# Experts' tokens beyond 128: from blocks of 64 with split weights to blocks of 32 with raw weights

## What was changed

The further blocks hold 32 rows instead of 64. Such a small block uses the weights as they were loaded, in f32, and a stationary operand of 32 columns; its output columns are spread over the four groups of 32 partitions of one PSUM bank, a group for each quarter of the output columns. Its rows are gathered as quarter rows, 128 partitions of 256 numbers. Its gate and up products now stand behind the up product of the expert before, its down product between gate and up of its own expert; its transposed h is kept in memory and copied by ScalarE to where the down product reads it. The two down pieces of an expert get two places each in turn, loads are released by counts of small blocks done as well, and the rows of a full block are gathered for two experts ahead. The router's table has a column for each full and each small block; its one-hot product is padded to 256 columns, and the third factor of the one-hot moves from GpSimd to VectorE.

```diff
-XR = 64
+XR = 32
 NTHR = (T - P + XR - 1) // XR
-NBLK = NE + (2 * (T - P) + 2 * (XR - 1)) // XR + 1
+NSM = 2 * NTHR
+NCOL = NE + NSM + 2
...
-                mm = nc.tensor.matmul(ps[:, TB, 0:3 * NCOL], ohp[:, i, :], ohb[:, i].rearrange("p v b -> p (v b)"),
-                                      start=(i == 0), stop=(i == PAIRS - 1))
+                mm = nc.tensor.matmul(ps[:, TB, 0:WIDE], ohp[:, i, :], ohw[:, i, :], start=(i == 0), stop=(i == PAIRS - 1))
...
 # SyncE
+            def load(e, place, n):
+                first = start(sp, e - 1)
+                done = first + more(sp, e - 1)
+                for p in range(GU):
+                    sp.wait_ge(s_wl, (e - 1) * GU + p + 1)
+                    if p == 0:
+                        sp.wait_ge(z_u, done + 1)
+                    g.load_piece(sp, e, p)
+                for p in range(GU, PIECES):
+                    if n:
+                        sp.wait_ge(s_dl, (e - 2) * DW + p - GU + 1)
+                        sp.wait_ge(z_d, 2 * first + 1)
+                    g.load_piece(sp, e, p, p + place * DW)
...
 # TensorE
-            def hidden_split(e, b):
...
+            def hidden_small(e):
+                def do(i, s):
...
+                    for p, bank, done in ((0, DN, z_g), (2, DN + 1, z_u)):
+                        for k in range(DK):
+                            a, half = k // 2, k % 2
+                            lhs = xT_s[:, a % 2, (2 * half + a // 2) * XR:(2 * half + a // 2 + 1) * XR]
+                            at = (k % (DK // 2)) * FF
+                            for q in range(Q4):
+                                mm = nc.tensor.matmul(ps[q * XR:(q + 1) * XR, bank, 0:P], lhs,
+                                                      raw[:, p + k // (DK // 2), at + q * P:at + (q + 1) * P],
+                                                      start=(k == 0), stop=(k == DK - 1))
+                        mm.then_inc(done, 1)
+                    turn_small(s + 1)
+                    pe.wait_ge(z_h, s + 2)
+                    nc.tensor.transpose(ps[:, HT, 0:P], h_s[:], g.ident[:]).then_inc(z_ht, 1)
...
+            def down_small(q, j):
+                def do(i, s):
...
+                    pe.wait_ge(z_hd, s + 1)
+                    for half in range(2):
+                        pe.wait_ge(z_o, 2 * s + 1 + half)
+                        for k in range(FK):
+                            lhs = hT_s[:, k * XR:(k + 1) * XR]
+                            for c in range(Q4):
+                                at = (k % 2) * D + c * W4 + half * P
+                                mm = nc.tensor.matmul(ps[c * XR:(c + 1) * XR, X + half, 0:P], lhs,
+                                                      raw[:, GU + q * DW + k // 2, at:at + P], ...)
+                        mm.then_inc(z_d, 1)
...
+            def body(e, q, j):
+                first, n = start(pe, e), more(pe, e)
...
+                gate(e)
...
+                smalls(pe, first, n, down_small(q, j))
+                up(e, first + n)          # the transposes of the next full block's rows follow in it
+                if not is_(e, LAST):
+                    ahead = more(pe, e + 1)
+                    smalls(pe, first + n, ahead, hidden_small(e + 1))
+                if not is_(e, 0):
+                    down(e - 1)
+                pe.wait_ge(z_hc, done + 1)
+                turn_h(e)
...
 # ScalarE
+                smalls(act, first, n, down_small(first + n))
+                silu(e)
...
+                high(e + 1, 0)
+                high(e + 1, 1)
+                turned(e + 1)
+                high(e + 1, 2)
+                high(e + 1, 3)
+                smalls(act, first + n, ahead, silu_small)
...
+                down_parts(e, q, j)
+                h_high(e)
...
 # VectorE
+            def hidden_small(i, s):
+                dve.wait_ge(z_sg, s + 1)
+                dve.wait_ge(z_u, s + 2)
+                nc.vector.tensor_tensor(h_s[:], sg_s[:], ps[:, DN + 1, 0:P], ALU.mult).then_inc(z_h, 1)
+                copy_xT(s + 1)
+                dve.wait_ge(z_ht, s + 1)
+                nc.vector.tensor_copy(hT_a[:, bass.ds(i, 1), :], ps[:, HT, 0:P // 2].unsqueeze(1))
+                nc.vector.tensor_copy(hT_b[:, bass.ds(i, 1), :], ps[:, HT, P // 2:P].unsqueeze(1)).then_inc(z_hc, 1)
...
+                low(e + 1, 0)
+                low(e + 1, 1)
+                gated(e)
+                turned(e + 1)
+                low(e + 1, 2)
+                low(e + 1, 3)
+                smalls(dve, first + n, ahead, hidden_small)
+                down_parts(e, q)
+                h_low(e)
```

More of the change, by code:

```diff
@@ L3649, in vector @@
             nc.vector.tensor_copy(m.more[:], nbk[:])
-            ch.done(nc.vector.scalar_tensor_tensor(low[:], mid(nbk[:], NE), 1.0, low[:], ALU.add, ALU.mult))
+            ch.done(tt(low[:], mid(nbk[:], NE), low[:], ALU.mult))
             ch.done(nc.vector.tensor_reduce(ends[:], low[:], AX, ALU.add))
-            ch.done(nc.vector.scalar_tensor_tensor(base[:], ends[:], -1.0, nbk[:], ALU.add, ALU.subtract))
+            ch.done(tt(base[:], ends[:], nbk[:], ALU.subtract))
             nc.vector.tensor_copy(m.start[:], base[:])
-            ts(m.behind[:], base[:], -1.0, 0.0, ALU.add, ALU.max)
-            ch.done(nc.vector.scalar_tensor_tensor(ends[:], base[:], float(BASE // MORE), nbk[:], ALU.mult, ALU.add))
-            ch.done(ts(ends[:], ends[:], float(MORE), None, ALU.mult))
+            ch.done(nc.vector.scalar_tensor_tensor(ends[:], base[:], float(COL), eidx[:], ALU.mult, ALU.add))
             ch.done(tt(pos[:], ps[:, PR, 0:NT * NE].rearrange("p (c e) -> p c e", e=NE), mid(ends[:], NT), ALU.add))
@@ L3668, in vector @@
             ch.done(nc.vector.tensor_copy(field[:], field_i[:]))
[L3669 to L3674, removed]
@@ L3675, in vector @@
-            ch.done(tt(inl[:], inl[:], in_64, ALU.mult))
-            tt(inl[:], inl[:], half[:], ALU.add).then_inc(s_inl, 1)
-            nc.vector.scalar_tensor_tensor(blk[:], blk[:], float(BASE // MORE), first_at, ALU.mult, ALU.add)
+            in_32, in_main, of_32, first_small, expert_at = (field[:, i] for i in range(5))
+            edge = float(P - XR)
+            nc.vector.scalar_tensor_tensor(half[:], of_32, edge, in_main, ALU.is_le, ALU.mult)
+            ts(past[:], of_32, -edge, 0.0, ALU.add, ALU.max)
@@ new lines, in vector @@
+            nc.vector.scalar_tensor_tensor(main[:], of_32, edge, expert_at, ALU.is_le, ALU.mult)
+            ts(small[:], of_32, edge, None, ALU.is_gt)
+            ch.done(nc.vector.tensor_copy(wth[:], wt_all))
+            nc.vector.scalar_tensor_tensor(blk[:], past[:], float(COL // XR), first_small, ALU.mult, ALU.add).then_inc(s_v, 1)
+            ch.n += 1
+            tt(inl[:], half[:], in_32, ALU.add).then_inc(s_inl, 1)
+            dve.wait_ge(s_v, ch.n)
+            nc.vector.scalar_tensor_tensor(blk[:], blk[:], float(COL * (NE - 1)), small[:], ALU.add, ALU.mult).then_inc(s_v, 1)
@@ L3687, in vector @@
             tt(ohp[:, NT:PAIRS], last(inl[:, NT:PAIRS], P), mid(lane[:], NT), ALU.is_equal).then_inc(s_oh, 1)
             dve.wait_ge(s_tb, 1)
[L3689 to L3692, removed]
+            nc.vector.tensor_scalar(m.tab[:], ps[:, TB, 0:NE + 1], spare[:, 0:1], None, ALU.add)
@@ L3694, in router_programs @@
+            ch.done(nc.vector.tensor_copy(m.tw[:, 1:NE + 1], ps[:, TB, NCOL:NCOL + NE]))
+            tt(m.tw[:, 1:NE + 1], m.tw[:, 1:NE + 1], ps[:, TB, 2 * NCOL:2 * NCOL + NE], ALU.add)
+            nc.vector.tensor_scalar(m.row[:], ps[:, TB, 0:NE], spare[:, 0:1], None, ALU.add)
         return Programs(sync, gpsimd, tensor, scalar, vector, s_mm, s_st=None, sems=None)
@@ L3749, in place_pieces, with load_piece @@
     rows = d["w_expert_down"][0].rearrange("e (k p) n -> e p k n", p=P)
[L3750 to L3754, removed]
+    g.pieces = g.big[:, 0:PLACES * PC].rearrange("p (q n) -> p q n", n=PC)
+    g.s_piece = [g.sem(f"e_piece_loaded{i}") for i in range(PLACES)]
+    def load_piece(sp, e, p, place=None):
+        half, q = p % 2, p if place is None else place
         src = (pairs[p // 2] if p < GU else rows)[e][:, 2 * half:2 * half + 2, :]
-        sp.dma_start(g.pieces[:, p, :].rearrange("p (k n) -> p k n", k=2), src).then_inc(g.s_piece[p], 16)
+        sp.dma_start(g.pieces[:, q, :].rearrange("p (k n) -> p k n", k=2), src).then_inc(g.s_piece[q], 16)
     g.load_piece = load_piece
 FAR = 65536.0
+TABLE_BANK = 5
+SMALL_X_AT = 17536
+SMALL_XT_AT = 18816
+SMALL_SILU_AT = 19968
 def stage_experts(g, m):
@@ L3806, in stage_experts @@
         to_p, to_s = (g.sb("e_" + n, [P, 1], U32, ctx=ctx) for n in ("before_to_prompt", "before_to_sample"))
+        idx_z, rows_z = (g.sb("e_small_" + n, [P, 1], U32, ctx=ctx) for n in ("idx", "rows"))
+        quarter, spare = (g.sb("e_small_" + n, [P, 1], ctx=ctx) for n in ("quarter", "spare"))
         row_l, row_b, far_b, tw_l, tw_b, both = (g.sb("e_" + n, [P, 1], ctx=ctx) for n in (
@@ L3831, in stage_experts @@
```

(224 more changed lines are left out.)

376 lines of the change are left out of this document (160 added, 216 removed).

## The computation

```python
def hier_moe(x, w_rg, b_rg, w_re, b_re, w_eg, w_eu, w_ed):   # x: 1056 rows of 1024
    ...                          # top-1 group of 4, then top-2 of the 4 experts in it; weights wts
    h = silu(xb @ w_eg[e]) * (xb @ w_eu[e])    # per expert e: 1024 -> 512, twice
    out = h @ w_ed[e]                          # 512 -> 1024
    y[token] += out * wts
    ...
x = x + hier_moe(rmsnorm(x, norm_ffn), ...)    # then a final rmsnorm
```

## Baseline

| what | value |
| --- | --- |
| time, median of 3 runs | 1990.14 us |
| the profiled execution: its own time, and its span | 1989.6 us, 1987.4 us |
| TensorE busy, share of the span | 1912.9 us, 96% |
| VectorE, ScalarE, GpSimd busy | 1016.1, 754.2, 405.4 us |
| DMA, whole span | 324.33 MB, 163 GB/s |
| the experts' stage in the trace | from about 1555 us to the end |
| full-width gate and up products in it | 17 blocks (272 matmuls of line 4037, 16 a block) |
| half-width ones (blocks of 64) | 6 blocks (96 matmuls of line 4064, 16 a block) |

### Profiler output for the unedited kernel

The page is one execution under the profiler, slowest core; times in us unless marked ns, Lnnn a source line. Parts: engine busy times, 40 slices in busy tenths (PEclk is TensorE's granted clock), DMA queues, the critical chain, the costliest instruction groups (busy, mean ns, idle before and its releaser), DMA issues. The chain is left out here.

```text
span 1987.4 us, 32334 instructions
## 1 busy us (share of the span) xinstructions
PE 1912.9 (96%) x11976; PEld 1719.8 (87%) x11977; DVE 1016.1 (51%) x1221; ACT 754.2 (38%) x1105; POOL 405.4 (20%) x513
## 2 busy tenths in 40 slices
PE   7999999999999999999999999999999799999995
PEld 5888999999999999889998799888788788887884
DVE  4314355553556565546114431445544666786785
ACT  4322122222244444523112232433321455775674
POOL 2000100000255545541111000000100221332224
PEclk9999999999999999999999999999999899999998
DMA  6122233333343444498434121446125387998997
GB/s 208 61 92 66 75 86 95 85 86 111 89 129 113 142 119 129 143 316 284 147 105 152 53 75 32 159 170 254 35 94 221 120 270 242 373 382 306 317 315 276
DMA packets 224593, 324.33 MB, mean 163 GB/s; under 512 B 15149, under 2 KB 158029, under 8 KB 224449
## 3 DMA queue, kind: packets, MB, share of 16 engines
q1 hardware_dynamic: 189924, 271.96, 40.1%
q0 software_dynamic: 7344, 25.38, 5.0%
q10 hardware_dynamic: 27232, 25.66, 3.7%
HBM read 250.97 MB, written 73.28 MB: 163 GB/s over the span
## 5 line engine op out<-in xcount | busy, mean ns | idle before, releaser
L4158 ACT ACTIVATE e_w_high<-big 128x2048 fp32r<-128x2048 f32 x94 | 175.5, 1909 | 32.9 <-PEq L3704 20.7
L286 PE MATMUL psum<-hT_high,t_w_high 128*128 128x352 f32 x528 | 171.2, 324 | 0.0
L288 PE MATMUL psum<-hT_high,t_w_low 128*128 128x352 f32 x528 | 170.2, 322 | 0.0
L287 PE MATMUL psum<-hT_low,t_w_high 128*128 128x352 f32 x528 | 170.2, 322 | 0.0
L4299 DVE TENSOR_TENSOR e_w_low<-big,e_w_high 128x2048 fp32r<-128x2048 f32 x64 | 143.8, 2287 | 36.0 <-ACT e_w_high L4158 30.1
L286 PE MATMUL psum<-hT_high,scan_w_high 128*128 128x352 f32 x384 | 131.3, 342 | 0.0
L288 PE MATMUL psum<-hT_high,scan_w_low 128*128 128x352 f32 x384 | 124.5, 324 | 0.0
L287 PE MATMUL psum<-hT_low,scan_w_high 128*128 128x352 f32 x384 | 123.8, 322 | 0.0
L4037 PE MATMUL psum<-e_w_high,e_xT 128*128 128x512 f32 x272 | 107.4, 395 | 3.0 <-DVE e_xT L4295 3.0
L4039 PE MATMUL psum<-e_w_high,e_xT 128*128 128x512 f32 x272 | 106.1, 390 | 0.0
L4038 PE MATMUL psum<-e_w_low,e_xT 128*128 128x512 f32 x272 | 106.0, 390 | 0.0
(11 more groups left out here) (623 smaller groups left out, 4971.4 us busy)
## 6 DMA issues: line engine op xcount, KB each, us to landing
big<-in_w_expert_gate SPq DMA_DIRECT2D x32, 1024.0 KB, 7.7
big<-in_w_expert_up SPq DMA_DIRECT2D x32, 1024.0 KB, 9.5
big<-in_w_expert_down SPq DMA_DIRECT2D x32, 1024.0 KB, 12.4
t_w<-in_w_in SPq DMA_DIRECT2D x24, 512.0 KB, 4.7
m_gates<-gate_scr SPq DMA_DIRECT2D x22, 528.0 KB, 4.5
x_scr<-t_conv_out ACTq DMA_DIRECT2D x20, 512.0 KB, 4.6
gate_scr<-s_gate_tanh ACTq DMA_DIRECT2D x16, 528.0 KB, 3.3
scan_w<-in_w_gate SPq DMA_DIRECT2D x16, 512.0 KB, 4.1
```

The costliest lines, as they stand in the source:

```text
L286: nc.tensor.matmul(out, ah, w_h, start=start, stop=False)
L287: nc.tensor.matmul(out, ah, w_l, start=False, stop=False)
L288: return nc.tensor.matmul(out, al, w_h, start=False, stop=stop)
L4158: return nc.scalar.activation(dst, src, ACT.Copy)
```

## On the chip

Change in run time: +2.1%.

The changed kernel took 2031.16 us (median of four runs, 2030.26 to 2035.43) against 1990.16 us for the kernel before: a ratio of 1.0209, 95% interval 1.0196 to 1.0222. It is slower by 2.1%, or 41 us. The profiled execution's span grew from 1987.4 to 2029.2 us.

What follows compares the result with a forecast made beforehand. TensorE was taken to bound the experts' stage. First small blocks save 33 us, second ones give back about 13, DMA queues and down's second places a little: about 20 us less, 1969 us, range 1947 to 1988 us.

Steps and rivals of the forecast that it cites:

- That TensorE bounds the stage: Experts' stage: TensorE is busy almost throughout, and an expert's beat is the sum of its matmuls.
- The price of the products: Small block's matmuls in four overlapping column groups: 4.6 us for gate and up, 2.3 us for down.
- A first small block, 9.9 us, saving 4.4 us at six experts: An expert's first small block: products, 0.5 us transposes, 2.4 us waiting for h on VectorE; replaces a 14.3 us block.
- A second block, about 9 us: A second small block at one expert costs about 9 us more.
- One or two second blocks: Of seven experts with further rows, one or two should exceed 32, so about 13 us goes back.
- Expert 0, saving 7 us: Expert 0's block of 64, at full width, put at about 17 us; its small block saves about 7.
- The router: Router: its wider one-hot costs about what its product saves.
- The rival that the prediction named: Nearly all seven experts need two small blocks, about 19 us against 14.3; near 2018 us; slower overall had chance 0.14.
- the DMA queues: Queues at 9 tenths in several late slices take a little of the gain where experts without further blocks follow each other.

## Looking back

### Why the prediction was wrong

The main cause of the slowdown of 41 us (1990 to 2031 us) is the second small block of experts 0, 2 and 3, which the cut from 64 to 32 rows creates. With these three blocks left out (their rows too) the kernel took 1988.9 us, a ratio of 1.0004 to the kernel before. Each costs about 13.6 us, almost as much as the whole block of 64 that it was split off from (14.3 us), though its matmuls take 5.7 us.

The forecast was 20 us less: 33 us gained by seven experts' first small blocks, 13 us given back by one or two second ones. The measured counterparts are nothing gained and 41 us given back. So of the 61 us between forecast and result, 33 lie in the first blocks and 28 in the second ones. (Below, the stage is timed by the SiLUs of the experts' full blocks on ScalarE, one for each expert.)

**That TensorE bounds the stage** was true before, and ceased to be. The prediction added up TensorE's durations and one wait. After the change TensorE was busy for 19 us less and the kernel took 41 us longer: the time lies in chains through ScalarE, VectorE and GpSimd, each of which works in the order of its program. The other steps rest on this one.

**The price of the products** was right in kind, and a little high: 3.70 us for gate and up and 1.96 us for down were measured, 4.6 and 2.3 forecast. The column groups do overlap.

**A first small block, 9.9 us, saving 4.4 us at six experts.** (The terms themselves add up to 9.8.) It cost 11.9 us at expert 10, and experts 9, 10 and 12 together saved 8.2 us in place of 13.2. The forecast had the right wait, for h behind the four low parts on VectorE, at 2.4 us; it was 3.65 us at expert 10 (the quicker products, 3.70 in place of 4.6 us, would explain 0.9 of that), 5.0 us at expert 12 and 9.0 us at expert 1. That 9.0 is mostly the second block's doing: with two places for a small block's output it was 3.67 us. The sum had no term for the clock. TensorE started the next product at the lower of its two, 1.2 GHz: the view of 4 us around the end of the wait at expert 10 and the one behind it show a granted clock of 0.61 and 0.97 (third column from the end; 1.00 is 2.4 GHz),

```profile
1858.00:1862.00 4.00, 3.80 (x10) 2.92 (x11) 0.83 (x4) 0.00 (x0) 2.23 (x3) 0.61 1.02 417
1862.00:1866.00 4.00, 4.00 (x20) 3.24 (x20) 0.00 (x0) 0.00 (x0) 0.00 (x0) 0.97 1.03 410
```

and eight or nine matmuls of 512 columns started every 0.43 us instead of 0.23, an estimated 1.7 us. With h moved ahead of two of the four parts the kernel took 2010.8 us, 18 us less, and expert 10's block cost 6.7 us.

**A second block, about 9 us.** 13.6 us were measured, and the sum had no term for the reason. The second block's output had to wait until the first one's had been added into memory; ScalarE stood still for 8.35, 7.79 and 7.75 us, with the SiLU of the full block and the next weights' high parts behind it. With two places for that output the kernel took 2017.1 us, 13 us less.

**One or two second blocks.** There were three. With three, the forecast's own terms still give 33 - 27 = 6 us faster, so the count alone does not turn the sign.

**Expert 0, saving 7 us.** Nothing was saved. Up to expert 1's SiLU, where the forecast had about 11 us saved with expert 1's share, the kernel was 17.2 us later, and with the second blocks left out still 0.8 us. Expert 0's steps show one wait after another: TensorE 4.7 us for the gathered rows and 2.6 and 2.5 us for the copies of h, ScalarE 8.35 us for the addition. That other experts' products are missing there to fill these waits is the likely reason; no run changed expert 0 alone. The router is not the reason: its part was forecast to cost nothing, and expert 0's gate product starts 0.6 us later than before.

**GpSimd** had no term at all. It gathers, adds, and waits for the end of each addition before its next gather, and small blocks give it both an addition and a gather more. That shows as waits of TensorE for rows at experts with no small block at all, 5 us at expert 14. It has a part in the missing gain too: with the second blocks left out, the stretches without small blocks were 12.9 us longer than before the change, and with h moved ahead as well 21.9 us; there TensorE waited 11.5 us for expert 5's rows, which GpSimd gathered only after an addition had ended. With both other waits removed the kernel with all its rows took 2004.4 us; letting GpSimd issue the gathers ahead of its wait as well took it to 1990.5 us, the time before the change.

So removing three waits gives the loss of 41 us back: 13 and 18 us for the first two, each taken away alone, 26 us for both, and 14 us more for the third. A gain in the whole time showed only where no second small block ran and h came first: 1973.3 us, with the second blocks' rows left out.

The rival that the prediction named, two small blocks at nearly all seven experts at 19 us each and 2018 us, had the right mechanism in part; three experts at 26 us for two were enough for 2031 us. The prediction also had the DMA queues take a share of the gain in the late slices. That is not what held the kernel: their share was 4 or 5 tenths in the slices where most was lost. At expert 9 TensorE did wait 6.6 us for loaded weights, but the interval before that expert's SiLU, 39.0 us before the change, was still 6.0 us shorter after it.

The Trainium skill's page "TensorEngine Tiling (Array Packing)", section "PSUM Bottleneck", warns that tiling speeds up TensorE but not what empties PSUM. In this trace the steps behind the quicker products did set the pace, but not by their own length: the instructions that read PSUM were short (0.28 us for h, 0.37 us for half an output), and it was their place in the order of their engine that cost.

### What to carry to other kernels

Halving a block's size pays only if the cost of a block falls with it: count the blocks that the data makes of it (seven blocks became ten here) and price the whole chain of a block, through every engine's program order and every single place, not its matmuls. When a product gets four times quicker, look at what its consumer stands behind on its own engine, for that is the new wait. And a wait for the end of a DMA belongs behind the issues that others need, not ahead of them.

### What the runs showed of the hardware that was not expected

An addition of 128 quarter rows (128 KB) into memory is slow to end: with the DMA queues a quarter busy (share 0.24) GpSimd went on 5.1 us after its issue began (1680.36 to 1685.45), and with the queues full (share 1.02) after 9.7 us (1679.37 to 1689.11, in the kernel without second blocks and with h first), for as many bytes. A full block's addition, four times the bytes, took 8.6 us with full queues (1664.39 to 1672.99), so in these rows fewer bytes did not bring the end of an addition sooner.

Small f32 matmuls in column groups feel the clock like any other. The same 64 matmuls of a small block took 3.70 us at the full clock, and 6.02 us, at a granted clock of 0.60, for expert 3's second one, which came after a wait of 7.45 us. The page "TensorE: Matmul & The Clock Gate" of the Trainium skill, section "What's actually happening", names the two rates, 1.2 GHz when idle and 2.4 GHz when busy; the matmuls of 512 columns that started every 0.43 us after such a wait and every 0.23 us otherwise are near them (1.2 and 2.2 columns a nanosecond).
